# A hybrid decoder layer: GpSimd's drain between a block's two parts becomes a semaphore, and VectorE's feed-forward sums and low parts are cut and spread

## The diff under test

Three things are done. In the mixer GpSimd's drain between the high and the low part of a block becomes a semaphore that the high part raises and GpSimd waits for; the feed-forward part's counts on that semaphore move up by the mixer's blocks, and ScalarE waits for GpSimd's last mixer split before its first weight block. The low parts of a hidden quad, three pairs of 696 columns and one single before, become seven pieces of one block each. Four mixes and seven low parts, which stood at the end of an `up` (three mixes) and in the first three steps of the next item, are laid out over the steps of the next two items by a table; ScalarE's high parts move with them.

```diff
+PART_STEPS = [[(0, 1), (2, 3), (4, 5), (6,), (7,), (8,), (9,), (10,)],
+              [(), (0,), (1,), (2,), (3,), (4,), (5,), (6,), (7,), (8,), (9,), (10,)]]
+HIGH_STEPS = [(1, 2, 3), (3, 4, 5)]
+def quad_before(x, j):
+    for back in (0, 1):
+        if x - back >= 1 and ITEMS[x - back - 1][0] == "up" and ITEMS[x - back - 1] != ("up", QUADS - 1):
+            yield ITEMS[x - back - 1][1], ITEMS[x - back][0] == "down", STEPS7 * back + j
+def hidden_parts(x, j):
+    return [(q, part) for q, down, step in quad_before(x, j) if step < len(PART_STEPS[down])
+            for part in PART_STEPS[down][step]] + ([(QUADS - 1, 7 + j)] if ITEMS[x - 1] == ("up", QUADS - 1) and j < 4 else [])
+def hidden_highs(x, j):
+    return [(q, HIGH_STEPS[down].index(step) + 1) for q, down, step in quad_before(x, j) if step in HIGH_STEPS[down]]
...
-                pool.tensor_tensor(w_hi[:, s, :], rw, zero[:, :].to_broadcast([P, WB]), ALU.subtract)
-                pool.drain()
+                pool.tensor_tensor(w_hi[:, s, :], rw, zero[:, :].to_broadcast([P, WB]), ALU.subtract).then_inc(w_high, 1)
+                pool.wait_ge(w_high, g + 1)
...
-                pool.wait_ge(w_high, f + 1)
+                pool.wait_ge(w_high, HALVES * MIXER_BLOCKS + f + 1)
...
-                    pe.wait_ge(v_low, 4 * up_count(p, 2 * g + 1) + {1: 1, 3: 1, 5: 2, 7: 2, 2: 3, 6: 3, 4: 4}[v])
+                    pe.wait_ge(v_low, STEPS7 * up_count(p, 2 * g + 1) + j + 1)
...
+                        act.wait_ge(w_split[RING - 1], HALVES * MIXER_BLOCKS // RING)
                         weight_high(0)
...
-                            if before and j < 3:
-                                hidden_high(p, before[1], j + 1)
+                            for earlier, part in hidden_highs(x, j):
+                                hidden_high(p, earlier, part)
...
-                v, count = ((1, 2), (5, 2), (2, 2), (4, 1))[part]
-                tt(some(ra, hid_lo(q, v), count, n), some(fa, hid_lo(q, v), count, n),
-                   some(ra, hid_hi(q, v), count, n).bitcast(F32), ALU.subtract).then_inc(v_low, 1)
+                tt(ra[:, hid_lo(q, v):hid_lo(q, v) + n], fv(hid_lo(q, v), n), ra[:, hid_hi(q, v):hid_hi(q, v) + n].bitcast(F32),
+                   ALU.subtract).then_inc(v_low, 1)
+            def hidden_part(p, q, x):
+                if x < 4:
+                    hidden_mix(p, q, (5, 7, 6, 4)[x])
+                else:
+                    hidden_low(p, q, x - 4)
...
-                    else:
-                        hidden_mix(p, q, 5)
-                        hidden_mix(p, q, 7)
-                        hidden_mix(p, q, 6)
...
-                            if p and item == ITEMS[0]:
+                            if p and item == ITEMS[0] and j < 3:
                                 prepare(p, 14 + j)
...
+                                if p and item == ITEMS[0] and j >= 3:
+                                    prepare(p, 14 + j)
...
-                            if before and j < 3:
-                                q = before[1]
-                                if j == 0:
-                                    hidden_mix(p, q, 4)
-                                    hidden_low(p, q, 0)
-                                hidden_low(p, q, j + 1)
-                            if item == (*ending, 0) and j == 0:
-                                hidden_low(p, QUADS - 1, 3)
+                            for earlier, part in hidden_parts(x, j):
+                                hidden_part(p, earlier, part)
```

More of the change, by code:

```diff
@@ L2020, in feed_forward @@
                         q = item[1]
-                        before = ITEMS[x - 1] if x and ITEMS[x - 1][0] == "up" and ITEMS[x - 1] != last_up else None
                         for j in range(STEPS7):
@@ L2854, in hidden_mix, with hidden_low @@
                 last.then_inc(mixed_ready, 1)
[L2856 to L2859, removed]
-                v, count = ((1, 2), (5, 2), (2, 2), (4, 1))[part]
-                tt(some(ra, hid_lo(q, v), count, n), some(fa, hid_lo(q, v), count, n),
-                   some(ra, hid_hi(q, v), count, n).bitcast(F32), ALU.subtract).then_inc(v_low, 1)
+            def hidden_low(p, q, x):
+                n, v = HALF_TOKENS[p], ORDER[x]
+                dve.wait_ge(v_high, 4 * up_count(p, q) + {1: 1, 3: 1, 5: 2, 7: 2, 2: 3, 6: 3, 4: 4}[v])
+                dve.wait_ge(mixed_ready, 4 * up_count(p, q) + {1: 1, 5: 3, 6: 4, 2: 4, 7: 3, 3: 3, 4: 4}[v])
+                tt(ra[:, hid_lo(q, v):hid_lo(q, v) + n], fv(hid_lo(q, v), n), ra[:, hid_hi(q, v):hid_hi(q, v) + n].bitcast(F32),
[5 more added lines that the diff above has]
+                    hidden_low(p, q, x - 4)
             def up_step(p, item, j):
@@ L2883, in up_step @@
                     if last_up:
-                        hidden_mix(p, q, 5)
-                        hidden_mix(p, q, 7)
-                        hidden_mix(p, q, 6)
-                        hidden_low(p, q, 0)
+                        for x in (0, 1, 2, 4):
+                            hidden_part(p, q, x)
                 elif j == 6:
@@ L2897, in up_step @@
                     if last_up:
-                        hidden_low(p, q, 1)
-                        hidden_mix(p, q, 4)
-                        hidden_low(p, q, 2)
-                    else:
-                        hidden_mix(p, q, 5)
-                        hidden_mix(p, q, 7)
-                        hidden_mix(p, q, 6)
+                        hidden_part(p, q, 5)
+                        hidden_part(p, q, 3)
+                        hidden_part(p, q, 6)
             def down_step(p, item, j):
```

## The computation

```python
h = rmsnorm(x) * g_mix
z = h @ w_in                          # 1024 x 4112; then the two branches
x = x + merged @ w_out
h2 = rmsnorm(x) * g_ffn
x = x + square(relu(h2 @ w_ff1)) @ w_ff2   # 1024 -> 4096 -> 1024
y = rmsnorm(x) * g_final
```

## Baseline

| | |
|---|---|
| median of three runs | 2985.31 us (2982.86 to 2986.14) |
| profiled execution: time, span | 2982.31 us, 2980.5 us |
| TensorE matmul busy | 2710.0 us (91%) |
| VectorE, ScalarE, GpSimd busy | 1836.2, 1125.5, 1567.4 us |
| granted TensorE clock, whole span | 0.972 |
| a feed-forward step (VectorE's first reads of two following `down` steps begin at 1664.87 and 1666.77 us) | 1.90 us |

### Its profile

One profiled execution on the slowest core, in us unless ns is written; L12 is line 12 of the kernel. 1 busy time (PEld: TensorE's weight loads), 2 busy tenths in 40 slices (PEclk: granted clock), 3 DMA queues, 4 the chain that ended last, 5 costly groups with the idle time before them and its releaser, 6 DMA issues.

```text
span 2980.5 us, 44153 instructions
## 1 busy us (share of the span) xinstructions
PE 2710.0 (91%) x16558; PEld 2530.2 (85%) x16558; DVE 1836.2 (62%) x3163; ACT 1125.5 (38%) x1944; POOL 1567.4 (53%) x1205
## 2 busy tenths in 40 slices
PE   6999999879989999998989999878999986899987
PEld 4788888657989999998989889878899986899987
DVE  8847556363332647646576766677766668765775
ACT  3222222222222222331354544454444455444544
POOL 3444543344544443444466666656666664666664
PEclk9999999989999999999999999989999998999999
DMA  4555566675445546765244444535444453544443
GB/s 140 167 138 137 123 195 212 179 210 138 134 111 125 120 134 183 224 203 128 75 119 128 125 125 128 158 95 187 128 123 129 128 161 97 180 127 131 125 125 115
DMA packets 271589, 425.45 MB, mean 143 GB/s; under 512 B 26096, under 2 KB 161168, under 8 KB 271248
## 3 DMA queue, kind: packets, MB, share of 16 engines
q1 hardware_dynamic: 190448, 271.29, 31.1%
q0 software_dynamic: 34816, 67.12, 10.5%
q10 hardware_dynamic: 46112, 84.21, 8.8%
HBM read 372.06 MB, written 117.58 MB: 164 GB/s over the span
## 4 chain that ended last, share of the span: by engine, by line
PE 62%; DVE 13%; issue 11%; DVEq 5%; ACT 3%; POOLq 2%; POOL 2%; DMA 1%; ACTq 0%; SPq 0%
PE ps L866 19%; PE ps L868 18%; PE ps L867 18%; DVE r_h L2179 4%; POOLq L800 2%; DVE f_h L2179 2%; DVEq L2871 2%; DVE f_h L2787 2%; DVE f_z L2179 1%; DVEq L2848 1%; PE ps L1045 1%; POOL w_lo L801 1%; ACT w_hi L1878 1%; POOL w_hi L799 1%; ACT f_h L1946 1%
## 5 line engine op out<-in xcount | busy, mean ns | idle before, releaser
L867 PE MATMUL ps<-r_h,w_hi 128*128 128x348 f32 (+3 forms) x2632 | 897.5, 341 | 0.0
L856 POOL TENSOR_TENSOR w_lo<-f_g,w_hi 128x512 fp32r<-128x512 f32 x336 | 456.9, 1363 | 311.7 <-ACT w_hi L1878 311.3
L856 POOL TENSOR_TENSOR w_lo<-w_raw,w_hi 128x512 fp32r<-128x512 f32 x336 | 461.4, 1376 | 267.4 <-ACT w_hi L1878 267.1
L866 PE MATMUL ps<-r_h,w_hi 128*128 128x512 f32 (+3 forms) x1520 | 538.1, 354 | 39.2 <-DVE r_h L2179 20.7
L801 POOL TENSOR_TENSOR w_lo<-w_raw,w_hi 128x512 fp32r<-128x512 f32 x200 | 292.2, 1461 | 459.5 <-issue 445.3
L868 PE MATMUL ps<-r_h,w_lo 128*128 128x512 f32 (+3 forms) x1520 | 531.8, 350 | 0.0
L867 PEld LDWEIGHTS ps<-r_h,w_hi 128*128 128x128 f32 x2632 | 501.6, 191 | 28.7 <-issue 1.2
L866 PE MATMUL ps<-r_o,w_hi 128*128 128x348 f32 (+1 forms) x1344 | 436.8, 325 | 74.3 <-DVE f_z L2179 63.8
L2179 DVE TENSOR_TENSOR f_z<-f_z,ps 128x348 f32<-128x348 f32 (+3 forms) x704 | 354.6, 519 | 226.7 <-PE ps L868 226.7
L866 PE MATMUL ps<-r_z,w_hi 128*128 128x352 f32 (+3 forms) x1120 | 386.2, 345 | 69.6 <-DVE f_h L2179 50.9
L799 POOL TENSOR_TENSOR w_hi<-w_raw,zero 128x512 fp32r<-128x512 f32 x200 | 260.4, 1302 | 350.1 <-PE ps L868 323.8
(11 more groups left out here) (365 smaller groups left out, 4512.8 us busy)
## 6 DMA issues: line engine op xcount, KB each, us to landing
w_raw<-wpack SPq DMA_DIRECT2D x344, 256.0 KB, 2.7
f_g<-wpack SPq DMA_DIRECT2D x144, 256.0 KB, 2.7
w_raw<-up_sums SPq DMA_DIRECT2D x102, 256.0 KB, 2.6
f_g<-down_sums SPq DMA_DIRECT2D x102, 256.0 KB, 2.7
up_sums<-wpack POOLq DMA_DIRECT2D x48, 512.0 KB, 6.3
down_sums<-wpack POOLq DMA_DIRECT2D x48, 512.0 KB, 7.3
f_g<-up_sums SPq DMA_DIRECT2D x90, 256.0 KB, 2.7
w_raw<-down_sums SPq DMA_DIRECT2D x90, 256.0 KB, 2.7
```

Source lines behind the costliest of these rows:

```text
L856: pool.tensor_tensor(w_lo[:, s, :], raw(s), w_hi[:, s, :].bitcast(F32), ALU.subtract).then_inc(w_split[s], 1)
L866: pe.matmul(out, wh, h, start=first, stop=False, skip_group_check=more)
L867: pe.matmul(out, wh, l, start=False, stop=False, skip_group_check=more)
```

## Timing with the edit

The kernel now needs 5.4% less time.

The kernel takes 2823.87 us (median of 4 runs, 2819.95 to 2825.0), against 2984.09 us for the kernel before: a ratio of 0.9461, 95% interval 0.9445 to 0.9477, or 160 us. The profiled execution took 2824.57 us, its span is 2822.8 us, and the granted clock over it 0.981 (0.972 before). TensorE is busy for 2681.3 us, 95% of the span.

The account below looks back on a forecast made before the run. TensorE was taken to bound both parts, with only its waits to be won: 2985 us less 84 in the feed-forward part and 36 in the mixer gave 2865 us, range 2832 to 2915.

Parts of the forecast that it names:

- both mechanisms: Feed-forward part: moving VectorE's bunched work shortens TensorE's waits; mixer: a semaphore for GpSimd's drain removes TensorE's waits.
- both terms: Feed-forward part: 84 us of TensorE's waits for VectorE; mixer: 36 us of its waits for GpSimd's low parts.
- Three quarters of the 112 us come back, 84 us: Feed-forward part: laying out VectorE's bunched work wins back 84 of the 112 us TensorE waits for it.
- the quarter held back: Feed-forward part: the share of TensorE's 112 us of waits for VectorE not expected back; 84 us were.
- Nearly all of TensorE's 42.9 us of waits for GpSimd, 36 us: Mixer: a semaphore costs far less than a mean drain of 2.6 us, so 36 of 42.9 us go.
- The drain is idle for 445 us but only 43 us of it are on the path: Mixer: the drain idles GpSimd for 445 us, but TensorE waited for those low parts only 42.9 us, in seven waits.
- The way to end slower: Feed-forward part: pieces at 0.99 us, 1.6 us more per quad, nothing regained, about 3026 us; chance of slower 0.04.

## Afterwards

### Why the prediction was wrong, point by point

The sum was 2985 - 84 - 36 = 2865 us, with a range from 2832; the kernel takes 2823.87. Direction and both mechanisms held, so the direction was not luck; both terms were sized too small.

**The main cause** of the gain is that VectorE's bunched sums and low parts were spread over two items. The feed-forward change alone, with the drain left in, took 2883.67 us against 2988.09, a ratio of 0.9649, so 105 us. The spread does it and not the cut: the old pairs of 696 columns at the new places gave 0.9624, and single pieces in the old place made the kernel slower, 1.0048. In the kernel after TensorE's waits for VectorE there are 17.9 us, before 112.1, and a group of two ups and two downs takes 54.0 us, before 58.5. TensorE is busy for 53.7 of these 54, so there is little left to win in a group. The rest of the gain is the mixer's: with the drain replaced by the semaphore alone the kernel took 2928.22 us, 60 us less.

**The step that failed** is the price of a wait: both terms counted TensorE's idle time alone and left the time of its matmuls unchanged. Between the two traces TensorE's idle time fell by some 40 us in the mixer and 90 in the feed-forward part, near the 36 and 84 of the sum. Its matmuls were also busy for 15.3 and 13.3 us less, 29 of the 41 us by which the sum was off.

**Three quarters of the 112 us come back, 84 us.** This term was mis-sized; 105 us came back (97 to 113). For the quarter held back the prediction gives no row: it says that only the down steps with a mix fall behind, by a tenth of a microsecond, and that the banks can bear that. In the trace after it is the other way round: a step of two reads and one mix took VectorE 1.64 us in the median, one with a piece 1.91, as long as TensorE's step. The waits for the reads in the downs shrank from 63.8 us to 7.5. Of the 13.3 us of matmul time about half is clock: 49 fewer matmuls ran at half clock, where one follows another after 0.29 us and not 0.16, some 6 us. The other half is an estimate: a matmul's record of 0.32 us overlaps the next by 0.16, and each of 37 waits that are gone had cost this overlap too, some 6 us.

**Nearly all of TensorE's 42.9 us of waits for GpSimd, 36 us.** This term was mis-sized as well; the semaphore alone took 60 us off (52 to 68). All of these waits went, and with them slow matmuls. Behind the longest wait, 21.6 us, TensorE started at half its clock of 2.4 GHz, and matmuls that otherwise follow every 0.23 us came every 0.43 us for 4 us. In the mixer with the semaphore alone TensorE was idle for some 41 us less, and the same 8515 matmuls were busy for 14.5 us less: 126 of them ran at half clock, 212 before.

**The drain is idle for 445 us but only 43 us of it are on the path.** Right in kind. GpSimd's drain took 0.15 us where no DMA had been issued since the last block, and 3.3 us in the median, up to 9.9, where one had; all but 11 us of its idle time lie there. Wherever it lasted over 0.3 us, 105 times, it ended 0.17 to 0.18 us after the landing of the DMA that GpSimd had issued last. Of the 42.9 us that TensorE waited, 27.7 fell between 540 and 660 us, behind a row of drains of 5 to 9 us from 520 us on. By the Trainium skill (PSUM — Partial Sum Buffer, Engine vs sequencer instructions) a drain "waits for the engine to go fully idle"; the trace agrees, with GpSimd's own DMA counted in, and with the semaphore on the high part no such idle time is left.

**The way to end slower: pieces at 0.99 us, nothing of the 112 us back, 3026 us.** Its condition came true, and more: a piece took 1.09 us, and VectorE's low parts took 365 us in all, before 247. Its consequence did not. With a piece in each down step VectorE's reads began 1.91 us apart in the median, TensorE's own pace, and ahead of the first read of the next group VectorE still stood idle for 7.1 us, before and after: the dearer pieces filled time that nobody waited for. What counted, by the runs with the pairs spread and with the pieces in the old place, was how long VectorE stood between two of TensorE's results.

### What to carry to other kernels

When an engine that is busy for two thirds of the time makes another wait, look in the timeline for bunches ahead of the read that is waited for, and move the work before making it cheaper: here the low parts took half as long again in all and the kernel still gained 105 us. Price a wait of TensorE by its idle time and by what its matmuls lose around it, here 29 us beside 130. On an engine that also issues DMAs, order two dependent instructions by a semaphore on the first and not by a drain, which here lasted until the DMA had landed.

### What the runs showed of the hardware

A subtraction on VectorE with both inputs in SBUF ended late when it started while a subtraction of GpSimd was running. Of the 224 pieces of 348 columns in the kernel after, 164 began within one and took 1.30 us on average (0.75 to 1.62); the other 60 took 0.50 to 0.52. VectorE's timeline of the kernel after has one piece that began ahead of GpSimd's instruction and one that began within it:

```profile
1489.24 0.51 DVE L2201 TENSOR_TENSOR r_h<-f_h,r_o 128x348 fp32r<-128x348 f32 x1
...
1544.16 1.12 DVE L2201 TENSOR_TENSOR r_h<-f_h,r_o 128x348 fp32r<-128x348 f32 x1
```

GpSimd's timeline of the same kernel at those times:

```profile
1489.59 1.31 POOL L878 TENSOR_TENSOR w_lo<-f_g,w_hi 128x512 fp32r<-128x512 f32 x1 [0.42 <-ACT w_hi L1900]
...
1543.60 1.30 POOL L878 TENSOR_TENSOR w_lo<-f_g,w_hi 128x512 fp32r<-128x512 f32 x1 [0.60 <-ACT w_hi L1900]
```

The late piece ends at 1545.28 us, 0.38 us after GpSimd's instruction does (1544.90), and all 164 end 0.37 to 0.38 us after it: they look as if they had waited for its end. Reads with one input in PSUM took 0.50 to 0.52 us throughout. So the price of such an operation hangs on where it stands: on average a piece took 0.71 us in the kernel before, 0.81 with the pairs cut in the old place and 1.09 in the kernel after. That is why the price read before did not hold after. By the Trainium skill (SBUF — State Buffer, Who interferes with whom) a VectorE instruction with two SBUF inputs contends with a GpSimd instruction that reads SBUF, and the order of issue decides which of the two blocks. The traces agree, also the other way round: with the old pairs at the new places, GpSimd's low part of 1.30 us took 1.66 in the median where a low part of VectorE had started first (175 times; one at 1653.78 us, behind a pair from 1653.42 to 1654.30).
